# Retrieval loop of a streaming-encoder block: the second operand of the dots read from PSUM instead of SBUF

## The chip, the cores and the metric

One core of a Trainium2 chip runs the whole program in one launch. The metric is device time in microseconds, from the first to the last instruction and what little lies around them; lower is better. Three runs of the kernel before gave 2176.78, 2175.07 and 2172.28 us, median 2175.07. TensorE is the matrix engine, VectorE, ScalarE and GpSimd are the others that compute, SyncE only issues DMAs here. SBUF is the working memory (128 partitions), PSUM the small memory of 8 banks (128 x 512 float32 each) into which TensorE writes and which VectorE and ScalarE can read and write.

## The reference, cut to what matters

The block has two parts over 512 tokens of 1024 channels, all float32. The first (attention and a gated delta rule) isn't touched. The second, `peer`, picks for each token and each of 8 heads 16 experts out of 16384 and adds them up:

```python
def block(xb):                                   # 128 tokens at a time
    qy = (xb @ w_query).reshape(PEER_BLOCK, PEER_HEADS, 2, PEER_DQ // 2)
    ...                                          # scores, top 16 of 128 twice, top 16 of the 256 sums
    gates = jax.nn.softmax(top_s, axis=-1)
    u = expert_down[eidx]
    act = jax.nn.gelu(jnp.einsum('td,thkd->thk', xb, u).astype(jnp.float32), approximate=False)
    ve = expert_up[eidx]
    return jnp.einsum('thk,thkd->td', (gates * act).astype(xb.dtype), ve)
```

`xb` is the normalised, modulated row `h2` of each token. So every (token, head, expert) needs one row of 1024 numbers of `expert_down`, a dot product of it with the token's `h2`, and one row of `expert_up`, weighted by the result. The rows are data-dependent: 4 tiles of 128 tokens x 128 experts x 2 tables x 512 KB, 537 MB in all.

## The kernel before, in words

The tokens are four tiles of 128 (`NT` = 4, `HT` = 2). Tiles 0 and 1 are retrieved while the other work for tiles 2 and 3 goes on around them, in an order written out by a planner (`build_order`). Tiles 2 and 3 are retrieved afterwards in a rolled loop, and nothing else runs then. For a tile an "expert" is: the k-th choice of a head for all 128 tokens at once, one row for each partition. A head has 16 experts, a tile 128.

What each engine does in the loop, for an expert:

- GpSimd issues two gathers (L589, an indirect DMA of 128 rows of 4 KB; the row numbers lie in SBUF, `idx0` and `idx1`): the U row (from `peer_u`) into one of 8 U slots, the V row (from `peer_v`) into one of 8 V slots. The slots are parts of `pool_e` and of buffers that are done by then: `Vr` and `gT` for U, `qaug` for V. The order is u, u, v, v. Before a pair of U gathers it waits until the dots that read those slots are done (`dot_ready`), before a pair of V gathers until TensorE has used those slots (`e_free`), before a head until its row numbers are there (`idx_ready`).
- VectorE computes the dot (`dot`, L1350): one `scalar_tensor_tensor` that multiplies the U slot by `h2` and writes the sum into `dots`. The products overwrite the U slot. Both operands are in SBUF: the slot and `H2[:, t, :]`. Two experts later (`LAG`) it makes the diagonal of weights (`weigh`, L1327). After the dots 0, 3, 6 and 9 of a head it works on a quarter of the next head's top-16 choice (`choose`).
- ScalarE applies gelu to the dot (L903), and once a head the softmax's exponential (L898).
- TensorE multiplies the diagonal with the V row (`weighted`, L1767) and adds up in PSUM banks 6 and 7 (`BANK_Y`); the whole tile is summed there.

At the end of a tile ScalarE copies the two banks to `H2[:, t, :]` (`keep`, L927), clears them (`clear`, L915) and takes the root of the mean square (`root`, L948); VectorE scales, adds to `X` (`finish`, L1374 to L1377), and SyncE writes it out. The first of these, for tiles 0 and 1, stands between the planned part and the loop: ScalarE's stream has `keep`, `clear`, two `root`, VectorE's two `finish`, and then each has its loop.

Banks 0 to 4 of PSUM are used in turn by the matmuls of the planned part, bank 5 for attention's output. The last job in them is the scores of tiles 2 and 3 (`sc`), which ScalarE copies out (L892). In the loop these six banks are idle.

Of the kernel before, what the change touches and what calls it, by code (L numbers as in the profile page):

```python
# [24 lines left out]
S = 512  # L25
NT = S // P
HS = S // 2
HT = NT // 2
# [31 lines left out]
N_Q = 16  # L60
# [193 lines left out]
def hybrid_block(nc, x_rows, x_cols, c_cols, w_tiles, w_small, b_small, ada_cols, ada_rows, gains_cols,  # L254
# [4 lines left out]
    with ctx:  # L259
        def sb(name, shape, dt=F32):  # L260
            return ctx.enter_context(nc.sbuf_tensor(name, shape, dt))

        def sem(name):
            return ctx.enter_context(nc.semaphore(name))
# [29 lines left out]
        H2 = sb("H2", [P, NT, D])  # L294
# [72 lines left out]

        PS = ctx.enter_context(nc.psum_tensor("PS", [P, 8, S], F32))

        def bank(job):  # L370
            return PS[:, jobs[job][0], :]

# [51 lines left out]
        xroot_ready = sem("xroot_ready")  # L424
        x1_ready = sem("x1_ready")
        h2_ready = sem("h2_ready")
        idx_ready = sem("idx_ready")
        top_ready = sem("top_ready")
        gate_ready = sem("gate_ready")
# [18 lines left out]
        def wait_free(eng, job):  # L448

            eng.wait_ge(free[jobs[job][0]], jobs[job][1])  # L450
# [201 lines left out]
        def _(act):  # L652
# [12 lines left out]
            for k in range(KD):  # L665
                ins = act.mul(silu_cb[:, k, :], ones[:, :], silu_c[:, k:k + 1])
# [8 lines left out]
            def norm(u):  # L675
                wait_full(act, ("xsq", u))
                frees(act.activation(T1, bank(("xsq", u))[:, 0:HS], ACT.Sqrt, bias=eps[:, 0:1], scale=1.0 / D),
                      ("xsq", u))

                act.wait_ge(mod_cols, 2)  # L680
                for k in range(KD):
                    act.wait_ge(root_ready, KD * u + k + 1)
                    act.activation(hT[:, k, :], hT[:, k, :], ACT.Identity, bias=shift1[:, k:k + 1],
                                   scale=scale1[:, k:k + 1]).then_inc(h_ready, 1)
# [5 lines left out]
            def conv(u, c):  # L690

                pad = pads[c % 2]
                ps = bank(("conv", u, c))
                wait_full(act, ("conv", u, c))
                if c >= 2:

                    act.wait_ge(conv_ready, N_CONV * u + c - 1)
                if u:
                    act.copy(pad[:, 0:CONV - 1], tails[:, c, :])
                else:  # L700
                    act.mul(pad[:, 0:CONV - 1], ones[:, 0:CONV - 1], 0.0)
                    act.copy(tails[:, c, :], ps[:, HS - CONV + 1:HS])
                act.copy(pad[:, CONV - 1:], ps[:, 0:HS])
                frees(act.mul(gT[:, c, :], ps[:, 0:HS], convw[:, c, CONV - 1:CONV]), ("conv", u, c))
                if c >= 1:
                    conv_silu_of(u, c - 1)

            def gz(u, c):
                if c == 0:
                    conv_silu_of(u, N_CONV - 1)  # L710
                wait_full(act, ("gz", u, c))
                frees(act.activation(gzT[:, c, :], bank(("gz", u, c))[:, 0:HS], ACT.Silu), ("gz", u, c))

                if c < 2:
                    unit_squares(u, c)
# [196 lines left out]
            def clear():  # L912

                nothing = ones[:, 0:1].to_broadcast([P, S])
                act.mul(PS[:, BANK_Y, :], nothing, 0.0)  # L915
                act.mul(PS[:, BANK_Y + 1, :], nothing, 0.0).then_inc(y_zero, 1)

            def keep(t, static):

                if static:  # L920
                    act.wait_ge(y_whole, t + 1)
                    row = H2[:, t, :]
                else:
                    act.wait_ge(e_free, (t + 1) * (PH * TOPK) + LATER)
                    act.sem_inc(seen_act, 1)
                    row = H2[:, bass.ds(t, 1), :].rearrange("p a b -> p (a b)")
                act.copy(row[:, 0:S], PS[:, BANK_Y, :])  # L927
                act.copy(row[:, S:D], PS[:, BANK_Y + 1, :]).then_inc(y_out, 1)
                act.wait_ge(y_out, t + 1)
                if not static:  # L930
                    act.sem_inc(seen_act, 1)
# [19 lines left out]
            def sums(t):  # L951
# [17 lines left out]
                "choose": lambda h, part: gate_exp(h, h % 2) if part == 3 else None,  # L969
                "expert": gelu_pair,  # L970
            })
            keep(HT - 1, True)
            clear()
            for t in range(HT):
# [15 lines left out]
        def _(dve):  # L990
# [270 lines left out]
            def chain(ins):  # L1261

                dve.drain()  # L1263
# [46 lines left out]
            def gates(head, p):  # L1310

                dve.wait_ge(gate_ready, head + 1)
                chain(dve.reciprocal(gate[p][:, TOPK + 2:TOPK + 3], gate[p][:, TOPK + 1:TOPK + 2]))
                dve.tensor_scalar(wts[p][:, :], gate[p][:, 0:TOPK], gate[p][:, TOPK + 2:TOPK + 3], None,
                                  ALU.mult)
                dve.drain()

            def weigh(head, p, k):

                dve.wait_ge(gelu_ready, head * TOPK + (k + 1))  # L1320
                m = count_pe(head * TOPK + k) if isinstance(head, int) else k
                if not isinstance(head, int):

                    dve.wait_ge(e_free, head * TOPK + (k + 1 - NDG + LATER))
                elif m >= NDG:
                    dve.wait_ge(e_free, m + 1 - NDG)
                dve.tensor_scalar(diag[:, m % NDG, :], ident[:, :], acts[p][:, k:k + 1],  # L1327
                                  wts[p][:, k:k + 1], ALU.mult, ALU.mult).then_inc(diag_ready, 1)
# [19 lines left out]
            def dot(p, k, rows, h2):  # L1348

                dve.scalar_tensor_tensor(out=rows, in0=rows, scalar=1.0, in1=h2, op0=ALU.mult,  # L1350
                                         op1=ALU.mult, accum_out=dots[p][:, k:k + 1]).then_inc(dot_ready, 1)
# [19 lines left out]
            def finish(t, at_t):  # L1371

                dve.wait_ge(fss_ready, t + 1)
                chain(dve.reciprocal(stat[:, 44:45], stat[:, 36:37]))  # L1374
                chain(dve.scalar_tensor_tensor(out=at_t(H2), in0=at_t(H2), scalar=stat[:, 44:45],
                                               in1=mods[:, 3, :], op0=ALU.mult, op1=ALU.mult))
                dve.tensor_tensor(out=at_t(X), in0=at_t(X), in1=at_t(H2), op=ALU.add).then_inc(fin_ready, 1)  # L1377
                dve.drain()
# [13 lines left out]
                wait_free(dve, ("sc", 1, j))  # L1392
            for t in range(HT):
                finish(t, lambda tile: tile[:, t, :])
            with dve.Fori(HT, NT) as t:
                with dve.Fori(0, PH // 2) as b:
                    for p in range(2):
                        head = t * PH + b * 2 + p
                        ahead = t * PH + b * 2 + (p + 1 - HEADS)
                        gates(head, p)  # L1400
                        h2 = H2[:, bass.ds(t, 1), :].rearrange("p a b -> p (a b)")
                        for k in range(TOPK):
                            slot = k % U_SLOTS[1]
                            dve.wait_ge(u_landed[1][slot],
                                        head * (16 * TOPK // U_SLOTS[1]) + (k // U_SLOTS[1] + 1) * 16
                                        - HEADS * (16 * TOPK // U_SLOTS[1]))
                            dot(p, k, u_slots[1][slot], h2)
                            if k >= LAG[1]:
                                weigh(head, p, k - LAG[1])
                            if k % 3 == 0 and k // 3 < 4:  # L1410

                                choose(1, ahead % HEADS if p else ahead, 1 - p, k // 3)
                        for k in range(TOPK - LAG[1], TOPK):
                            weigh(head, p, k)
                finish(t, lambda tile: tile[:, bass.ds(t, 1), :].rearrange("p a b -> p (a b)"))
# [457 lines left out]
```

## Time and profile before

| | |
|---|---|
| median of three runs | 2175.07 us (2172.28 to 2176.78) |
| profiled execution: span, first to last instruction | 2172.1 us |
| TensorE matmul, weight load | 1742.9 us (80%), 1122.4 us (52%) |
| VectorE | 1431.1 us (66%) |
| ScalarE | 558.1 us (26%) |
| GpSimd | 1191.0 us (55%) |
| DMA moved | 653.16 MB, mean 301 GB/s |
| loop over tiles 2 and 3 | from about 1427 us to 2169 us |

A time of the profiled execution's own isn't given beside its span; the span is the figure that the rows add up to. The page in 40 equal slices of 54.3 us (tenths of each engine's time; PEclk is the granted clock of TensorE in tenths of full speed; GB/s what the DMA engines moved):

```profile
PE   7999999976878798787899868857777766777775
DVE  0523322037788878888878787877677768677675
ACT  1522221021355427512333031121111111112111
POOL 2000000007656577566577667667777776777775
PEclk8999999988989899898999989989988997889988
DMA  8443234429989798788899999999999998999996
```

The retrieval begins in the 10th slice. The loop is the part from the 27th slice on. PE is TensorE, DVE VectorE, ACT ScalarE, POOL GpSimd. The share of GpSimd counts its gathers (the time in which it makes the descriptors of an indirect DMA), not the sequencer's work between them. In a timeline a row has its start, its length and in brackets the idle time of its engine ahead of it, with what ended it; "issue" is idle time in which the engine waited for nothing that the profile shows.

### The profile page before, as it was taken

Reading aid. Unit: us, or ns where it says so; the run is one execution under the profiler, and the core shown is the slowest. Engines: PE = TensorE matmul, PEld = TensorE weight load, DVE = VectorE, ACT = ScalarE, POOL = GpSimd, SP = SyncE. Lnnn points to the kernel's source line nnn. Section 1 sums busy time; section 2 is a strip of 40 time slices with the busy share of each in tenths; the row PEclk is TensorE's granted clock in tenths of the full one; section 3 lists DMA queues with packets and bytes.
Section 4 is the critical chain, followed back from the end, with each engine's and each line's share of the span. In section 5 each row is a group of like instructions: output and inputs, shape, how many; then the busy total and the mean of one; then the engine's idle time right before and its main releaser. Section 6 shows DMA issues by size and latency. Waiting matters only on the chain. (4 is left out here: it accounts for less than half of the span.)

```text
span 2172.1 us, 23919 instructions
## 1 busy us (share of the span) xinstructions
PE 1742.9 (80%) x6788; PEld 1122.4 (52%) x6788; DVE 1431.1 (66%) x3407; ACT 558.1 (26%) x1222; POOL 1191.0 (55%) x1060
## 2 busy tenths in 40 slices
PE   7999999976878798787899868857777766777775
PEld 7888888864555475555666636522223322222222
DVE  0523322037788878888878787877677768677675
ACT  1522221021355427512333031121111111112111
POOL 2000000007656577566577667667777776777775
PEclk8999999988989899898999989989988997889988
DMA  8443234429989798788899999999999998999996
GB/s 295 130 139 119 79 117 136 146 87 355 399 280 330 281 407 316 250 299 275 294 409 394 408 326 404 379 344 366 368 358 365 382 366 333 371 368 371 360 380 242
DMA packets 178360, 653.16 MB, mean 301 GB/s; under 512 B 20096, under 2 KB 20304, under 8 KB 177504
## 3 DMA queue, kind: packets, MB, share of 16 engines
q0 software_dynamic: 148112, 541.77, 66.9%
q1 hardware_dynamic: 29952, 109.20, 14.5%
q8 instruction: 48, 0.79, 0.1%
q10 hardware_dynamic: 208, 1.08, 0.1%
q14 instruction: 40, 0.33, 0.0%
HBM read 649.84 MB, written 2.10 MB: 300 GB/s over the span
## 5 line engine op out<-in xcount | busy, mean ns | idle before, releaser
L1767 PE MATMUL PS<-pool_e,diag 128*128 128x512 f32 x1408 | 752.6, 677 | 324.9 <-DVE diag L1327 320.2
L589 POOL DMA_INDIRECT pool_e<-in_peer_u,idx x384 | 479.3, 1248 | 742.5 <-DVE idx L1306 473.2
L1767 PEld LDWEIGHTS PS<-pool_e,diag 128*128 128x128 f32 x1408 | 281.3, 212 | 710.2 <-issue 365.3
L589 POOL DMA_INDIRECT pool_e<-in_peer_v,idx x448 | 480.7, 1073 | 155.9 <-issue 125.6
L1350 DVE SCALAR_TENSOR_TENSOR pool_e<-pool_e,H 128x1024 f32<-128x1024 f32 x384 | 469.4, 1223 | 109.9 <-DMA pool_e<-in_peer_u,idx 97.9
L1481 PE MATMUL PS<-hT,ring 128*128 128x256 f32 x1792 | 407.1, 386 | 3.3 <-ACT hT L881 3.3
L1481 PEld LDWEIGHTS PS<-hT,ring 128*128 128x128 f32 x1792 | 348.3, 195 | 76.2 <-issue 29.7
L903 ACT ACTIVATE acts<-dots 128x1 f32<-128x1 f32 x256 | 51.4, 203 | 608.6 <-DVE pool_e L1350 299.6
L1327 DVE TENSOR_SCALAR diag<-ident,acts,wts 128x128 f32<-128x128 f32 x416 | 140.9, 345 | 3.7 <-ACT acts L909 3.6
L1350 DVE SCALAR_TENSOR_TENSOR gT<-gT,H 128x1024 f32<-128x1024 f32 x64 | 78.4, 1225 | 78.3 <-DMA gT<-in_peer_u,idx 77.1
L909 ACT ACT_TABLE_LOAD x59 | 75.7, 1283 | 184.5 <-DVE pool_e L1350 184.4
L1767 PE MATMUL PS<-qaug,diag 128*128 128x512 f32 x256 | 120.6, 615 | 0.0
L1454 PE MATMUL PS<-ring,Vr 128*128 128x128 f32 x768 | 99.8, 296 | 13.2 <-DMA ring<-in_w_tiles 7.9
L1454 PEld LDWEIGHTS PS<-ring,Vr 128*128 128x128 f32 x768 | 97.5, 211 | 15.0 <-DMA ring<-in_w_tiles 8.8
L1350 DVE SCALAR_TENSOR_TENSOR Vr<-Vr,H 128x1024 f32<-128x1024 f32 x64 | 78.3, 1224 | 40.1 <-DMA Vr<-in_peer_u,idx 39.5
L909 ACT ACTIVATE acts<-dots 128x2 f32<-128x2 f32 x128 | 26.1, 204 | 249.3 <-DVE pool_e L1350 248.6
L1767 PEld LDWEIGHTS PS<-qaug,diag 128*128 128x128 f32 x256 | 52.3, 204 | 69.9 <-issue 66.1
L589 POOL DMA_INDIRECT Vr<-in_peer_u,idx x64 | 76.5, 1195 | 19.5 <-issue 19.2
L589 POOL DMA_INDIRECT gT<-in_peer_u,idx x64 | 74.2, 1160 | 19.5 <-issue 19.5
L589 POOL DMA_INDIRECT qaug<-in_peer_v,idx x64 | 68.4, 1068 | 19.5 <-issue 17.7
L1343 DVE SCALAR_TENSOR_TENSOR scores<-pool_e,acts,scores 128x1024 f32<-128x1024 f32 x47 | 60.4, 1284 | 4.1 <-DMA pool_e<-in_peer_v,idx 2.5
L1343 DVE SCALAR_TENSOR_TENSOR H<-pool_e,acts,H 128x1024 f32<-128x1024 f32 x47 | 60.4, 1285 | 2.4 <-DMA pool_e<-in_peer_v,idx 0.8
(323 smaller groups left out, 1907.0 us busy)
## 6 DMA issues: line engine op xcount, KB each, us to landing
ring<-in_w_tiles SPq DMA_DIRECT2D x200, 512.0 KB, 4.5
pool_e<-in_peer_v,idx POOLq DMA_INDIRECT x448, 6.3
pool_e<-in_peer_u,idx POOLq DMA_INDIRECT x384, 6.5
hT<-in_x_cols SPq DMA_DIRECT2D x2, 1024.0 KB, 8.3
mods<-in_ada_rows POOLq DMA_DIRECT2D x1, 2048.0 KB, 11.5
out_x<-X SPq DMA_DIRECT2D x4, 512.0 KB, 6.5
scores<-in_gain_rows POOLq DMA_DIRECT2D x1, 1536.0 KB, 15.9
X<-in_x_rows POOLq DMA_DIRECT2D x1, 1024.0 KB, 19.1
```

Of the source, the lines that this page charges most:

```text
L589: pool.indirect_dma_start(out=slot, out_offset=None, in_=table, in_offset=bass.IndirectOffsetOnAxis(ap=idx_sb[p][:, k:k + 1], axis=0),).th ...
L903: act.activation(acts[p][:, k:k + 1], dots[p][:, k:k + 1], ACT.Gelu).then_inc(gelu_ready, 1)
L909: act.activation(acts[h % 2][:, k - 1:k + 1], dots[h % 2][:, k - 1:k + 1], ACT.Gelu).then_inc(gelu_ready, 2)
L1327: dve.tensor_scalar(diag[:, m % NDG, :], ident[:, :], acts[p][:, k:k + 1], wts[p][:, k:k + 1], ALU.mult, ALU.mult).then_inc(diag_ready, 1)
L1343: ins = dve.scalar_tensor_tensor(out=y, in0=v, scalar=acts[p][:, k:k + 1], in1=y, op0=ALU.mult, op1=ALU.add)
L1350: dve.scalar_tensor_tensor(out=rows, in0=rows, scalar=1.0, in1=h2, op0=ALU.mult, op1=ALU.mult, accum_out=dots[p][:, k:k + 1]).then_inc(dot ...
L1454: ins = pe.matmul(ps[:, j * P:(j + 1) * P], silu_cb[:, k, :], w[:, k, :], start=(k == 0), stop=(k == KD - 1))
L1481: ins = pe.matmul(dst, w[:, k, :], src[:, m, :], start=(m == 0), stop=(m == len(ks) - 1))
L1767: ins = pe.matmul(PS[:, BANK_Y + half, :], diag[:, tile, :], rows[:, half * S:(half + 1) * S], start=False, stop=False, skip_group_check=True)
```

## The change

ScalarE, between the planned part and `keep` of tile 1, copies `h2` of tiles 2 and 3 (four pieces of 128 x 512) into PSUM banks 0 to 3, once. It waits for the rows themselves and for the last score job of its own stream. VectorE, between `finish` of tiles 0 and 1 and its loop, waits for the copies. In the loop the dots read `h2` from these banks: for tile t the two neighbouring banks 2(t - 2) and 2(t - 2) + 1, in one instruction. All else stays; the products still go to the U slot in SBUF.

```diff
@@ hybrid_block @@
         PS = ctx.enter_context(nc.psum_tensor("PS", [P, 8, S], F32))
+
+        h2_bank = PS[:, 0:4, :]
...
+        h2_copied = sem("h2_copied")
@@ block.scalar, after follow({...}) @@
+            act.wait_ge(h2_ready, NT)
+            for t in range(HT, NT):
+                for half in range(2):
+                    wait_free(act, ("sc", 1, N_Q // 2 - 1))
+                    ins = act.copy(h2_bank[:, 2 * (t - HT) + half, :], H2[:, t, half * S:(half + 1) * S])
+                ins.then_inc(h2_copied, 1)
             keep(HT - 1, True)
             clear()
@@ block.vector @@
             for t in range(HT):
                 finish(t, lambda tile: tile[:, t, :])
+            dve.wait_ge(h2_copied, HT)
             with dve.Fori(HT, NT) as t:
                 with dve.Fori(0, PH // 2) as b:
                     for p in range(2):
...
-                        h2 = H2[:, bass.ds(t, 1), :].rearrange("p a b -> p (a b)")
+                        h2 = PS[:, bass.ds(t * 2 - 2 * HT, 2), :].rearrange("p a b -> p (a b)")
                         for k in range(TOPK):
...
                             dot(p, k, u_slots[1][slot], h2)
```

## Rows read from the trace of the kernel before

**Rows 1.** Stretches view, six heads of tile 2, six of tile 3.

```profile
1464.80:1736.80 272.00, 199.37 (x386) 78.65 (x386) 198.28 (x529) 41.02 (x123) 213.79 (x192) 0.90 0.98 368
1834.00:2107.00 273.00, 201.67 (x386) 78.54 (x385) 198.00 (x530) 40.90 (x123) 214.49 (x193) 0.89 0.98 370
```

**Rows 2.** Groups of GpSimd instructions, 1427 to 2151 us.

```profile
L589 POOL DMA_INDIRECT pool_e<-in_peer_v,idx x186 | 198.8, 1069 | 68.5 <-issue 51.2 <-PE PS L1767 17.3
L589 POOL DMA_INDIRECT pool_e<-in_peer_u,idx x124 | 144.5, 1166 | 40.9 <-issue 34.1 <-DVE pool_e L1350 3.4 <-PE PS L1767 3.4
L589 POOL DMA_INDIRECT Vr<-in_peer_u,idx x62 | 73.8, 1191 | 18.9 <-issue 18.6 <-PE PS L1767 0.3
L589 POOL DMA_INDIRECT gT<-in_peer_u,idx x63 | 72.6, 1152 | 19.2 <-issue 19.2
L589 POOL DMA_INDIRECT qaug<-in_peer_v,idx x64 | 68.4, 1068 | 19.5 <-issue 17.7 <-PE PS L1767 1.8
```

**Rows 3.** Waits of GpSimd, 1427 to 2151: us, times, longest.

```profile
POOL pool_e L589 <- PE PS L1767: 20.6, 29, 6.7
```

**Rows 4.** Timeline in the loop: start us, us, engine, line.

```profile
1602.78 1.22 DVE L1350 SCALAR_TENSOR_TENSOR pool_e<-pool_e,H 128x1024 f32<-128x1024 f32 x1 [1.76 <-DMA pool_e<-in_peer_u,idx]
1603.17 1.65 POOL L589 DMA_INDIRECT pool_e<-in_peer_u,idx  x1 [0.30 <-issue]
1606.15 1.23 DVE L1350 SCALAR_TENSOR_TENSOR pool_e<-pool_e,H 128x1024 f32<-128x1024 f32 x1
1606.38 1.81 POOL L589 DMA_INDIRECT pool_e<-in_peer_v,idx  x1 [0.30 <-issue]
```

**Rows 5.** Timeline, gathers beside VectorE instructions with a PSUM operand.

```profile
949.83 0.68 DVE L1193 TENSOR_TENSOR qaug<-qaug,PS 64x512 f32<-64x512 f32 x1 [0.78 <-PE PS L1669]
949.91 0.95 POOL L589 DMA_INDIRECT pool_e<-in_peer_v,idx  x1 [0.30 <-issue]
...
979.50 0.69 DVE L1159 TENSOR_TENSOR X<-PS,Vr 128x512 f32<-128x512 f32 x1 [0.20 <-PE PS L1566]
979.62 0.95 POOL L589 DMA_INDIRECT pool_e<-in_peer_v,idx  x1 [0.31 <-issue]
```

**Rows 6.** Groups of VectorE instructions: operand in PSUM, then all in SBUF.

```profile
L1241 DVE SCALAR_TENSOR_TENSOR H<-PS,stat,mods 128x512 f32<-128x512 f32 x8 | 5.6, 746 | 0.1
L1213 DVE SCALAR_TENSOR_TENSOR OBT<-OBT,gcols,pool_e 128x512 f32<-128x512 f32 x2 | 1.5, 752 | 0.1
```

**Rows 7.** Groups of VectorE instructions, 1427 to 2151 us.

```profile
L1350 DVE SCALAR_TENSOR_TENSOR pool_e<-pool_e,H 128x1024 f32<-128x1024 f32 x128 | 156.3, 1222 | 43.2 <-DMA pool_e<-in_peer_u,idx 39.8 <-issue 0.6
L1350 DVE SCALAR_TENSOR_TENSOR Vr<-Vr,H 128x1024 f32<-128x1024 f32 x64 | 78.3, 1224 | 40.1 <-DMA Vr<-in_peer_u,idx 39.5
L1350 DVE SCALAR_TENSOR_TENSOR gT<-gT,H 128x1024 f32<-128x1024 f32 x62 | 76.0, 1225 | 76.1 <-DMA gT<-in_peer_u,idx 74.8
L1301 DVE TENSOR_TENSOR work<-posf,iota 128x256 f32<-128x256 f32 x32 | 13.6, 426 | 2.4
```

**Rows 8.** DMA view, 1100 to 1200 us; slices of 2.5 us.

```profile
GB/s 410 406 410 415 408 408 410 413 408 403 413 408 406 408 411 405 410 367 360 344 395 408 418 413 408 405 406 293 406 416 403 369 393 416 415 410 411 406 413 403
DMA packets 10994, 40.08 MB, mean 401 GB/s; under 512 B 1222, under 2 KB 1222, under 8 KB 10989
pool_e<-in_peer_u,idx POOLq DMA_INDIRECT x30, 9.5
```

**Rows 9.** The same view, 1460 to 1740 us of the loop.

```profile
DMA packets 28337, 103.21 MB, mean 369 GB/s; under 512 B 3148, under 2 KB 3148, under 8 KB 28334
q0 software_dynamic: 28334, 103.17, 97.8%
pool_e<-in_peer_v,idx POOLq DMA_INDIRECT x74, 6.2
```

**Rows 10.** The timeline ahead of the loop, ScalarE.

```profile
1415.96 0.59 ACT L927 COPY H<-PS 128x512 f32<-128x512 f32 x1 [7.15 <-PE PS L1785]
1417.07 0.60 ACT L915 ACTIVATE PS<-ones 128x512 f32<-128x512 f32 x1
```

## The prediction

> **What bounds the kernel now.** The page's slices come first: they show a last third (1425 us on) in which TensorE and VectorE are 60 to 70% busy while the DMA engines show nines. That third is the rolled loop over tiles 2 and 3, which the change touches. The stretches view of it gives the steady pace: 192 gathers in 272 us, 193 in 273 [rows 1], that is 1.417 us for a gather of 128 rows of 4 KB (524,288 B), or 45.4 us for a head of 16 experts with its 32 gathers. VectorE works 198.3 of the 272 us and TensorE 199.4, so neither is the bound; the first dots wait for landings [rows 7]. Two candidates are left, and both look full: the DMA engines (97.8% busy [rows 9]) and GpSimd, which issues the gathers.
>
> GpSimd looks 78% busy, but the groups view shows what its idle time is: 499 gathers, 558.1 us of work, and ahead of nearly each one 0.30 us of "issue" [rows 2]. 558.1 + 499 x 0.30 = 708 us of a stretch of 724 us. What is left, some 16 us, is stalls at the starts of the two tiles: the 29 waits of the group on TensorE sum to 20.6 us, one alone is 6.7 us [rows 3], and the others are mostly the same 0.30 us. So GpSimd issues without a pause, and slots hardly ever hold it.
>
> Then its durations. A gather takes 0.95 us when nothing is in its way [rows 5]; the means of the loop are 1.07 to 1.19 us [rows 2]. The timeline says why: a dot runs from 1602.78 to 1604.00, the gather that starts at 1603.17 takes 1.65 us, so it ends 0.82 us after the dot; the next pair gives 1606.38 + 1.81 = 1608.19, and the dot ended at 1607.38: 0.81 us after [rows 4]. A gather that begins inside a dot stands still until the dot is over. Going through the loop, well over 200 of the 499 start inside a dot, and nearly all of these end 0.8 us after it. The dot reads both operands from SBUF. Where VectorE has one operand in PSUM, the gather that begins inside it takes 0.95 us although 0.60 and 0.57 us of the VectorE instruction are still to come [rows 5]; there are some ten such cases in the first half, none longer by that instruction. So I read the loop as bound by GpSimd's issue, and GpSimd's issue as held up by the dots.
>
> Whether the DMA engines could take more is shown elsewhere: from 1100 to 1200 us, with gathers and weight tiles together, they move 401 GB/s, most slices between 403 and 418, and a gather then lands 9.5 us after its issue, which is a queue [rows 8]. In the loop it is 369 GB/s and 6.2 us [rows 9]: no queue to speak of.
>
> **The change part by part.** The sum is made against the profiled execution, whose span is 2172.1 us; the lowest of the three times shown is 2172.28 and the median 2175.07, so what lies around the span is small, and I carry the difference over to the median.
>
> Added: four ScalarE copies of 128x512 into PSUM, ahead of the copy of tile 1's sums. The nearest row is ScalarE's clearing of a bank, 0.60 us, and before the copy of the sums ScalarE sits idle 7.15 us for TensorE [rows 10]. 4 x 0.60 = 2.4 us lies inside these 7.15: cost 0 (at most 2.4 if the idle time were gone). Their own waits (normalised rows, score copies) are for work done well before. The new wait of VectorE stands behind the output of tiles 0 and 1, which itself needs ScalarE's later instructions: already met, 0. The banks 0 to 3 are used by nothing after the last scores; the sums stay in 6 and 7.
>
> Changed: 256 dots of 128x1024, 1.22 us each [rows 7], now with the second operand in PSUM. Price of such a read: 746 ns for 128x512 with an operand in PSUM beside 752 ns with all in SBUF [rows 6], so from -0.01 us to, say, twice the duration (+1.22 us) if an instruction across two banks behaves unlike these; I take 0, by the row. The cover is VectorE's idle time, 73.7 us in 96 experts [rows 1], 0.77 us for each.
>
> Removed: the hold on GpSimd. Excess of the loop over 0.95 us: 558.1 - 499 x 0.95 = 84 us [rows 2]. Not all goes: five other instructions of a head read two SBUF operands (0.43 us each [rows 7], of which L1301 is two). What a hold costs grows with the square of its length: 80 x 0.43² against 254 x 1.22² is 4%. So 80 us of issue time goes and 4 stays: GpSimd would need 499 x (0.95 + 0.30) + 4 = 628 us where it needs 708, or 1.26 us a gather.
>
> What is late next: the DMA engines. At the plateau of about 408 GB/s a gather takes 1.285 us, at the mean of that stretch, 401, 1.307 us [rows 8]. Both are over 1.26, so the DMA engines set the pace by a hair; I take 1.30 us. 499 x 1.30 = 649 against 708: 59 us less. At the tile starts GpSimd fills its 16 slots while VectorE finishes a tile; it now fills them 16 x 0.12 = 1.9 us sooner and stands that much longer, twice: 4 us back. Net 55 us. Both ends of the unknown: GpSimd alone as the limit, 80 us; DMA engines that give nothing beyond today's rate, 0.
>
> At 1.30 us a gather a head takes 41.6 us; VectorE's 33 us of work (198.3 / 6) fits in it, and TensorE's 33.2.
>
> **Sum:** 2172.1 - 55 = 2117 for the span, 2175 - 55 = 2120 for the median.
>
> **Where the Trainium skill disagrees.** The gather of rows 4 reads its row numbers from SBUF and is held. The Trainium skill ("SBUF — State Buffer", Who interferes with whom) says two things of this: a VectorE instruction with two SBUF inputs contends with a GpSimd instruction that reads SBUF, but also, marked as inferred, that such an instruction leaves DMA issue alone, since descriptor generation needs the write interface. By the second the change would give nothing (that is rival D); rows 4 show the first. On the rate: the loop moves 369 GB/s, the earlier stretch 401. The Trainium skill ("DMA: Bandwidth & Descriptors", Where 436 GB/s comes from) gives about 358 GB/s as the share of HBM of a core and 368 as a cost-model figure. By these the loop stands at its roof already and the sum would be 0; rows 8 contradict both figures.
>
> **The rivals.**
> (A) The DMA engines are the bound already. For it: 97.8% busy [rows 9]. Against: 401 GB/s elsewhere [rows 8], no queue in the loop. If gathers alone can't be moved faster than full busy at today's cost, 708 x 2.2% = 16 us at best: 2159 to 2175.
> (B) Slots take the place of the hold. At 2.6 us an expert, a V slot comes round every 8 x 2.6 = 20.8 us. It is held for the landing (6.2 us, 9.5 with a queue [rows 8, 9]), two experts until its diagonal is made (5.2), a part of the top-k choice on VectorE (some 4) and TensorE (2): 17.4 to 20.7 us. So with a real queue GpSimd begins to stand. One stall of 1.5 us in each of 16 heads costs 24 of the 55: 2144. It could be 2138 to 2158.
> (C) Slower: the dot itself. If the two-bank PSUM read made it dearer, VectorE would be the bound from +0.77 us on. At twice the duration an expert takes 198.3/96 + 1.22 = 3.29 us instead of 2.83: 254 x 0.45 = 115 us more, 2290. Against: rows 6.
> (D) The change doesn't do what it says: the hold does not come from the second SBUF operand, but from VectorE's write to SBUF or its accumulator, which stay. Then 2175. Against: rows 5, where VectorE writes to SBUF too, though none has an accumulator.
>
> **How the numbers follow.** The forecast (DMA engines or GpSimd at 1.27 to 1.33 us a gather) has 0.68, own range 2103 to 2137; B 0.16; A 0.07; D 0.05; C 0.04. Likeliest: 2120. Range 2096 to 2158: from GpSimd alone as the limit (80 us) to the end of B. A measurement of this kernel can tell about 0.2%, 4.4 us. Faster: forecast, B, and most of A (0.05 of 0.07): 0.89; same: the rest of A and 0.04 of D, 0.06; slower: C and 0.01 of D, 0.05.
>
> **What would show it.** Right: gathers of the loop at 0.95 to 1.0 us in the mean, also those that begin inside a dot; dots still 1.22 to 1.3 us; loop at 395 to 410 GB/s; landing above 7 us; heads of 41 to 42.5 us; VectorE about 80% busy; new or longer GpSimd waits on TensorE if B has a part. The head of the loop at the same time as now, around 1427 us. Wrong: gathers still of 1.1 us (D), 370 GB/s with gathers of 0.95 us and a longer landing (A), dots over 1.9 us (C).

## The result, and the profile after

The changed kernel takes 2110.45 us in the median of six runs (2102.14 to 2113.26), the kernel before beside it 2173.68 (2168.3 to 2178.94): ratio 0.9688, 95% interval 0.9662 to 0.9714, or 63 us less. Forecast were 2120 us (55 less), range 2096 to 2158.

The page's slices after (one slice is 52.5 us): GpSimd and the DMA engines look hardly different from before.

```profile
PE   6999999976877798978889977876778776777786
DVE  1633322126878887898787888778787786877875
POOL 2000000005755567666567766776777775777774
DMA  8443333437988889877799999999999998999996
```

The rows that answer to those of before tell more. First the stretches of steady heads, as [rows 1]:

```profile
1459.00:1725.00 266.00, 208.43 (x420) 83.31 (x418) 212.07 (x574) 41.99 (x130) 197.16 (x209) 0.92 1.03 410
1794.00:2034.00 240.00, 183.51 (x377) 74.02 (x376) 193.28 (x521) 37.43 (x118) 178.84 (x190) 0.94 1.03 410
```

The DMA engines move 410 GB/s where it was 368 and 370. The groups of GpSimd in the loop, as [rows 2], and its waits, as [rows 3]:

```profile
L592 POOL DMA_INDIRECT pool_e<-in_peer_v,idx x186 | 177.2, 953 | 78.1 <-issue 44.0 <-PE PS L1777 31.4 <-DVE gT L1359 2.4
L592 POOL DMA_INDIRECT pool_e<-in_peer_u,idx x124 | 117.3, 946 | 45.0 <-issue 33.2 <-DVE pool_e L1359 7.5 <-PE PS L1777 2.7
L592 POOL DMA_INDIRECT qaug<-in_peer_v,idx x64 | 60.7, 948 | 19.5 <-issue 18.6 <-DVE pool_e L1359 0.6 <-PE PS L1777 0.3
L592 POOL DMA_INDIRECT gT<-in_peer_u,idx x63 | 59.7, 947 | 19.2 <-issue 18.3 <-DVE pool_e L1359 0.6 <-PE PS L1777 0.3
L592 POOL DMA_INDIRECT Vr<-in_peer_u,idx x62 | 58.7, 946 | 18.9 <-issue 15.5 <-PE PS L1777 3.4
```

```profile
POOL pool_e L592 <- PE PS L1777: 34.1, 42, 6.6
POOL pool_e L592 <- DVE pool_e L1359: 7.9, 2, 7.5
```

All means are 0.95 us now, where they were 1.07 to 1.19. 473.6 us of work instead of 558.1: 84.5 us are gone, the 4 I had left too. The waits for TensorE have grown from 20.6 us in 29 to 34.1 in 42, and one for VectorE is 7.5 us. The timeline shows two gathers that begin inside a dot, as [rows 4]:

```profile
1604.29 1.21 DVE L1359 SCALAR_TENSOR_TENSOR pool_e<-pool_e,PS 128x1024 f32<-128x1024 f32 x1
1605.25 0.95 POOL L592 DMA_INDIRECT Vr<-in_peer_u,idx  x1 [0.31 <-issue]
1605.68 1.21 DVE L1359 SCALAR_TENSOR_TENSOR pool_e<-pool_e,PS 128x1024 f32<-128x1024 f32 x1
1606.50 0.94 POOL L592 DMA_INDIRECT Vr<-in_peer_u,idx  x1 [0.30 <-PE PS L1777]
```

At 1605.25 the dot of 1604.29 has 0.25 us to go, at 1606.50 the dot of 1605.68 has 0.39; the gathers take 0.95 and 0.94 us. Counted in the trace, 197 gathers of the loop begin with more than 0.15 us of a dot still to go, and the longest of them takes 0.948 us. And the dots, as [rows 7], then the DMA view, as [rows 8] and [rows 9]:

```profile
L1359 DVE SCALAR_TENSOR_TENSOR pool_e<-pool_e,PS 128x1024 f32<-128x1024 f32 x128 | 155.5, 1217 | 24.8 <-DMA pool_e<-in_peer_u,idx 21.0 <-issue 1.1
L1359 DVE SCALAR_TENSOR_TENSOR gT<-gT,PS 128x1024 f32<-128x1024 f32 x64 | 78.0, 1218 | 62.0 <-DMA gT<-in_peer_u,idx 60.9
L1359 DVE SCALAR_TENSOR_TENSOR Vr<-Vr,PS 128x1024 f32<-128x1024 f32 x64 | 77.7, 1214 | 8.3 <-DMA Vr<-in_peer_u,idx 8.1
```

```profile
GB/s 410 409 409 410 410 407 410 410 410 409 409 408 410 410 410 411 410 409 409 410 410 409 411 409 409 410 409 410 410 409 410 411 410 409 409 410 410 409 411 409
DMA packets 28110, 102.39 MB, mean 410 GB/s; under 512 B 3120, under 2 KB 3120, under 8 KB 28107
q0 software_dynamic: 28107, 102.36, 102.6%
pool_e<-in_peer_v,idx POOLq DMA_INDIRECT x73, 8.1
```

Dots of 1.214 to 1.218 us: an operand in two PSUM banks costs nothing. The share of 102.6% adds up the times of the packets, so it can pass 100%. The DMA view shows what bounds the loop now: each slice of 6.25 us has 407 to 411 GB/s, and a gather lands 8.1 us after its issue (6.2 before). That is the plateau of [rows 8], now without a gap. At 410 GB/s a gather of 524,288 B takes 1.279 us, 32 of them 40.9 us; heads in the middle of a tile take 39.5 to 41.8 us, where they took 43.9 to 46.9.

The copies ahead of the loop, as [rows 10]:

```profile
1404.59 2.13 ACT L979 COPY PS<-H 128x512 f32<-128x512 f32 x4
1411.30 0.58 ACT L930 COPY H<-PS 128x512 f32<-128x512 f32 x1 [4.58 <-PE PS L1795]
```

They run from 1404.59 to 1406.72, and ScalarE still waits 4.58 us for TensorE after them. From the first softmax scaling of the loop (L1313 before, L1322 after) to the last output it is 1427.6 to 2169.1 us before, 741.5 us, and 1422.9 to 2097.2 after, 674.3 us: 67 us of the 72 between the two profiled executions lie in the loop. The other 5 lie ahead of it, where only the copies were added; over the traces of all the kernels here this first scaling comes anywhere between 1422.9 and 1431.3 us, and this execution is also the fastest of its six. So 67 us is what the change did to the loop, and 63 what the medians tell.

### The profile page after: what moved, and what is told of

The parts are those of the page before. It is cut to its first block and busy times, and to the rows that moved or that the text cites. A ratio compares the mean times of both kernels' runs of the same rounds, so it can differ in the third digit from the quotient of the medians.

```text
span 2100.2 us, 23924 instructions
## 1 busy us (share of the span) xinstructions
PE 1716.6 (82%) x6788; PEld 1115.2 (53%) x6788; DVE 1427.0 (68%) x3407; ACT 559.2 (27%) x1226; POOL 1111.6 (53%) x1060
## 5 line engine op out<-in xcount | busy, mean ns | idle before, releaser
L1777 PE MATMUL PS<-pool_e,diag 128*128 128x512 f32 x1408 | 734.0, 666 | 279.7 <-DVE diag L1336 270.2
L592 POOL DMA_INDIRECT pool_e<-in_peer_u,idx x384 | 457.6, 1192 | 738.3 <-DVE idx L1315 469.1
L592 POOL DMA_INDIRECT pool_e<-in_peer_v,idx x448 | 458.7, 1024 | 164.0 <-issue 118.3
L1359 DVE SCALAR_TENSOR_TENSOR pool_e<-pool_e,H 128x1024 f32<-128x1024 f32 x256 | 313.2, 1223 | 70.5 <-DMA pool_e<-in_peer_u,idx 62.7
L1359 DVE SCALAR_TENSOR_TENSOR pool_e<-pool_e,PS 128x1024 f32<-128x1024 f32 x128 | 155.5, 1217 | 24.8 <-DMA pool_e<-in_peer_u,idx 21.0
L1359 DVE SCALAR_TENSOR_TENSOR gT<-gT,PS 128x1024 f32<-128x1024 f32 x64 | 78.0, 1218 | 62.0 <-DMA gT<-in_peer_u,idx 60.9
L1359 DVE SCALAR_TENSOR_TENSOR Vr<-Vr,PS 128x1024 f32<-128x1024 f32 x64 | 77.7, 1214 | 8.3 <-DMA Vr<-in_peer_u,idx 8.1
L592 POOL DMA_INDIRECT Vr<-in_peer_u,idx x64 | 61.4, 959 | 19.5 <-issue 16.1
L592 POOL DMA_INDIRECT gT<-in_peer_u,idx x64 | 61.3, 958 | 19.5 <-issue 18.6
L592 POOL DMA_INDIRECT qaug<-in_peer_v,idx x64 | 60.7, 948 | 19.5 <-issue 18.6
```

The lines of the kernel that those rows point to most:

```text
L592: pool.indirect_dma_start(out=slot, out_offset=None, in_=table, in_offset=bass.IndirectOffsetOnAxis(ap=idx_sb[p][:, k:k + 1], axis=0),).th ...
L1777: ins = pe.matmul(PS[:, BANK_Y + half, :], diag[:, tile, :], rows[:, half * S:(half + 1) * S], start=False, stop=False, skip_group_check=True)
```

## The experiments

Eight kernels, each timed beside the kernel before. My theory: the dots' second SBUF operand held GpSimd, whose issue was the bound; now the DMA engines are. The rivals: the DMA engines were the bound before; the copies or PSUM as such help; the port of the second operand matters, whatever the first is.

**The copies alone.** From the changed kernel:

```diff
-                        h2 = PS[:, bass.ds(t * 2 - 2 * HT, 2), :].rearrange("p a b -> p (a b)")
+                        h2 = H2[:, bass.ds(t, 1), :].rearrange("p a b -> p (a b)")
```

> The copies and both waits are in, the dots of the loop read SBUF as before. Theory (the gain comes from the dots' second SBUF operand no longer holding GpSimd, the copies are hidden): the same as before, 2174 us within 5, gathers of the loop 1.12 us in the mean. Rival (something of the gain is the copies or the new order of the start): any part of the 63 us.

2176.14 us against 2178.51: ratio 0.999 (0.9969 to 1.0012). The gathers of its loop are as long as before, for example (1431 to 2155 us):

```profile
L592 POOL DMA_INDIRECT pool_e<-in_peer_v,idx x186 | 197.7, 1063 | 67.8 <-issue 50.6 <-PE PS L1777 17.2
L592 POOL DMA_INDIRECT pool_e<-in_peer_u,idx x124 | 143.6, 1158 | 41.3 <-issue 33.5 <-DVE pool_e L1359 4.1 <-PE PS L1777 3.7
```

The copies and waits cost and bring nothing; the gain is in the reads.

**Every second head from PSUM.**

```diff
-                        h2 = PS[:, bass.ds(t * 2 - 2 * HT, 2), :].rearrange("p a b -> p (a b)")
+                        h2 = (H2[:, bass.ds(t, 1), :] if p else PS[:, bass.ds(t * 2 - 2 * HT, 2), :]).rearrange("p a b -> p (a b)")
```

> Every second head of the loop reads its rows from SBUF, the others from PSUM. Theory: the hold is 80 us over 16 heads, so half of it, 40 us, comes back; heads from SBUF run at 1.42 us a gather as before, heads from PSUM at 1.28, since the DMA engines take no more: mean 1.35, 499 x 0.07 = 35 us under before, 2138 us (2132 to 2144). Gathers that start in a dot of a PSUM head take 0.95 us, in one of an SBUF head up to 2. Rival (the gathers hold back through something that stays as long as any dot reads SBUF, or the gain is all from one part of the loop): near 2173 or near 2110.

2135.0 us, ratio 0.98 (0.9765 to 0.9835), 43.5 us under the 2178.51 of the kernel before beside it (35 expected from 2173). Stretches of both tiles:

```profile
1470.00:1730.00 260.00, 197.68 (x388) 78.37 (x386) 198.83 (x531) 41.00 (x124) 201.52 (x193) 0.91 1.01 389
1850.00:2060.00 210.00, 158.02 (x312) 62.84 (x311) 159.57 (x431) 34.48 (x102) 161.85 (x159) 0.90 1.00 393
```

389 and 393 GB/s, midway between before and after. The total hold between 1440 and 2100 us is 39.8 us, where the kernel before has 82.4 in its stretch: half. It follows the heads too: 12 heads in the middle of the tiles take 46.3, 40.6, 44.4, 41.5, 43.5, 41.5 and 44.2, 41.8, 43.4, 41.7, 44.0, 41.9 us in turn. The gathers tell it one by one. Of those that begin with more than 0.15 us of a dot to go, the 100 in dots with the operand in PSUM take 0.945 us in the mean and 0.948 at most, the 111 in dots that read SBUF alone take 1.24 to 1.45 us in the mean, by slot, and up to 1.99. So the dose sets the effect, head by head.

**The operands swapped.**

```diff
-                            dot(p, k, u_slots[1][slot], h2)
+                            dve.scalar_tensor_tensor(out=u_slots[1][slot], in0=h2, scalar=1.0, in1=u_slots[1][slot],
+                                                     op0=ALU.mult, op1=ALU.mult,
+                                                     accum_out=dots[p][:, k:k + 1]).then_inc(dot_ready, 1)
```

> As the changed kernel, but the two operands of the loop's dots have changed places: first the row in PSUM, second the gathered slot in SBUF. Theory (it takes two SBUF operands to hold GpSimd): as the changed kernel, 2110 us within 5, all gathers 0.95 us. Rival (it is the second operand's read port, whatever the first is): the hold is back, gathers 1.12 us, 2173 us.

2109.24 us, ratio 0.9682 (0.9649 to 0.9715), as the changed kernel. A gather that begins in such a dot:

```profile
1603.08 1.22 DVE L1417 SCALAR_TENSOR_TENSOR Vr<-PS,Vr 128x1024 f32<-128x1024 f32 x1
1603.91 0.95 POOL L592 DMA_INDIRECT pool_e<-in_peer_u,idx  x1 [0.30 <-issue]
```

The dot has 0.39 us to go, the gather takes 0.95 us. It isn't the place of the operand: for this instruction one in PSUM is enough, first or second.

That two SBUF operands are needed for a hold is not so for every instruction of VectorE. The copy that starts a head's choice reads one SBUF tile, and in the changed kernel a gather that begins inside it is still held:

```profile
1502.64 0.29 DVE L1282 COPY work<-kaug 128x256 f32 x1
1502.70 1.04 POOL L592 DMA_INDIRECT Vr<-in_peer_u,idx  x1 [0.30 <-issue]
```

It ends 0.81 us after the copy. Such cases are few (4 in the copies of the loop, mean 1.01 us).

**A quarter of the bytes taken away, before.** The V rows of the loop are 2 KB, rows and instructions as many as ever (TensorE then uses the half row twice; these lines are left out):

```diff
-                gather(peer_v, p, k, v_slots[u][slot], v_landed[u][slot])
+                if u:
+                    gather(peer_v.rearrange("e (a d) -> (e a) d", a=2), p, k, v_slots[u][slot][:, 0:S], v_landed[u][slot])
+                else:
+                    gather(peer_v, p, k, v_slots[u][slot], v_landed[u][slot])
```

> The kernel before, but the V gathers of the loop fetch 2 KB a row instead of 4 (same number of rows and instructions; the sums of tiles 2 and 3 use the first half twice and rows of the table's first half, so the result of these tiles isn't the reference's): a quarter of the loop's bytes is gone. Theory (GpSimd's issue was the bound before): the time stays, 2165 to 2175 us, the DMA rate falls to some 280 GB/s, gathers land earlier. Rival (the DMA engines were the bound, 97.8% busy): 708 us of loop shrink until VectorE is the bound at some 36 us a head, 2173 - 120 = 2050 us or so, and at least 60 us less.

2202.36 us against 2178.51: ratio 1.0099 (1.0065 to 1.0133), slower by 24 us with less to move. The DMA view from 1480 to 1740 us and two groups of GpSimd from 1440 to 2160:

```profile
DMA packets 19571, 68.76 MB, mean 264 GB/s; under 512 B 2790, under 2 KB 2790, under 8 KB 19569
q0 software_dynamic: 19569, 68.74, 81.8%
pool_e<-in_peer_v,idx POOLq DMA_INDIRECT x66, 4.5
```

```profile
L589 POOL DMA_INDIRECT pool_e<-in_peer_v,idx x182 | 206.8, 1136 | 59.5 <-issue 51.2 <-PE PS L1770 8.3
L589 POOL DMA_INDIRECT pool_e<-in_peer_u,idx x122 | 156.1, 1280 | 39.0 <-issue 31.4 <-PE PS L1770 4.9 <-DVE pool_e L1353 2.4
```

264 GB/s at 81.8% busy, a V gather lands in 4.5 us, and the time has not come down: the DMA engines were not the bound before, although 97.8% busy. I had expected no change, though, and it is 1% more. GpSimd's gathers have become longer: 1.136 and 1.280 us for what was 1.069 and 1.166 [rows 2]. Counted in the trace from 1440 to 2150 us, 228 of 477 gathers start inside a dot with more than some 0.13 us of it to go (before 223 of 485, to 2140 us), but each is held 0.44 us in the mean instead of 0.35. The hold is 105 us instead of 82: 23 us more, where 24 are measured. So what a hold costs depends on where in the dot the gathers begin, and the trace shows that this has moved: all that start inside a dot do so 0.65 us after its start in the mean, before 0.77. That the earlier landings moved it is only argued: the dots start when a row lands, and GpSimd's rhythm follows the dots.

**The same after the change** (same edit on the changed kernel), timed together with the two below.

> The changed kernel with V gathers of 2 KB a row in the loop (the sums of tiles 2 and 3 aren't the reference's): a quarter of the loop's bytes gone. Theory (after the change the DMA engines are the bound at 410 GB/s, with GpSimd only 0.03 us a gather behind them): the loop gains just these 0.03 us, 499 x 0.03 = 15 us, and stops at GpSimd's 1.25 us a gather: 2095 us (2088 to 2104), 32 gathers in 40.0 to 40.3 us, no wait of GpSimd for TensorE in the middle of a head. Rival (GpSimd or the V slots are the bound after the change as well): 2110, the same. Second rival (the DMA engines were the only bound of both kernels): far less, 2050.

2096.99 us (2094.67 to 2101.73), ratio 0.9647 (0.9582 to 0.9712); against the 2108 and 2110 us of the other two, whose loop is that of the changed kernel and whose runs lie between 2105.55 and 2114.86, it is 11 to 13 us less. The whole times alone would not settle it, since two of the six runs of the changed kernel itself lie at 2102.14 and 2102.50; the loop does: from its first softmax scaling to the last output it takes 663.3 us, and 673.1 to 674.7 in the four kernels with the changed loop. Stretches:

```profile
1470.00:1710.00 240.00, 192.41 (x384) 76.24 (x382) 196.44 (x525) 40.26 (x122) 182.40 (x190) 0.91 0.89 311
1800.00:2020.00 220.00, 170.07 (x345) 67.05 (x344) 179.42 (x481) 35.89 (x111) 166.99 (x175) 0.93 0.89 311
```

311 GB/s at 0.89: the DMA engines have room again, and the loop gains only what GpSimd's own pace gives, heads in the middle of a tile of 40.2 us in the mean instead of 40.9, and none of GpSimd's waits in the middle of a tile is left. So after the change the DMA engines are the bound, with GpSimd 2% behind; and the same edit, which cost 24 us before, now helps.

**Tiles 0 and 1 as well, and its control.** The rows of the current tile in banks 4 and 5, three banks in turn for the other jobs; the control differs from it in the one line of the dot:

```diff
@@ both kernels @@
-TURN, BANK_O, BANK_Y = 5, 5, 6
+BANKS, FEW, BANK_O, BANK_Y = (0, 1, 2, 4, 5), 3, 3, 6
...
             def sums(t):
+                act.wait_ge(h2_ready, t + 1)
...
+                for half in range(2):
+                    ins = act.copy(h2_now[:, half, :], H2[:, t, half * S:(half + 1) * S])
+                ins.then_inc(h2_copied, 1)
@@ e6_all_tiles only @@
-                dot(h % 2, k, u_slots[0][slot], H2[:, h // PH, :])
+                dot(h % 2, k, u_slots[0][slot], h2_now.rearrange("p a b -> p (a b)"))
```

> The changed kernel, and the dots of tiles 0 and 1 too read their rows from PSUM (banks 4 and 5, filled when a tile begins; the matmul jobs of that part have three banks in turn instead of five). Theory: from 490 to 1423 us GpSimd isn't the bound, VectorE is over 80% busy and has only 4 U slots; the hold there (1.2 us a gather instead of 0.95) lies on the way from a free slot to the next dot, so a part of it comes back: 2090 us (2070 to 2115), if the fewer banks cost nothing; gathers of 0.95 us in the first part as well. Rival (the hold is hidden there, the banks cost): 2110 or more.

> As the run before in this call, banks and copies and waits alike, but the dots of tiles 0 and 1 read SBUF. It tells the price of three banks in turn from the gain of the reads: theory 2110 to 2125 us, so 0 to 15 us for the banks. The difference of the two runs is what the hold costs in the first part: theory 20 us or more, rival under 5.

2108.34 us, ratio 0.9698 (0.9631 to 0.9765), and the control 2109.98, ratio 0.9702 (0.9637 to 0.9767). No difference, and no price for the banks that these intervals could tell. The groups of GpSimd from 500 to 1400 us, first with the reads from PSUM, then the control:

```profile
L599 POOL DMA_INDIRECT pool_e<-in_peer_u,idx x248 | 294.2, 1186 | 275.8 <-DVE pool_e L1374 234.3 <-issue 41.5
L599 POOL DMA_INDIRECT pool_e<-in_peer_v,idx x249 | 245.4, 986 | 85.9 <-issue 71.4 <-PE PS L1794 14.6
```

```profile
L599 POOL DMA_INDIRECT pool_e<-in_peer_u,idx x250 | 324.2, 1297 | 225.5 <-DVE pool_e L1374 174.0 <-issue 51.5
L599 POOL DMA_INDIRECT pool_e<-in_peer_v,idx x250 | 267.3, 1069 | 84.3 <-issue 71.0 <-PE PS L1794 13.2
```

The gathers need 539.6 us instead of 591.5, 52 less, the time stays, and the waits of U gathers for a dot grow from 174.0 to 234.3 us. There GpSimd waits for VectorE, and a hold inside a wait costs nothing. My theory of a share on the path was wrong; the rival (hidden there) holds. Nor did the gathers of this part come down to 0.95 us (1.186 and 0.986). Of the 70 us of hold that are left, 63 are those of gathers that begin inside VectorE's own weighted additions (L1367, 128 x 1024, 1.28 us), which still read two SBUF operands; this doesn't touch the comparison.

**Shorter dots, all in SBUF.** The kernel before with:

```diff
-                            dot(p, k, u_slots[1][slot], h2)
+                            dot(p, k, u_slots[1][slot][:, 0:S], h2[:, 0:S])
```

> The kernel before, but the dots of the loop take only the first 512 of the 1024 elements (both operands in SBUF, so the result of tiles 2 and 3 isn't the reference's). The bytes and the gathers are all there. Theory (what a hold costs grows with the square of the dot's length, and the hold is the whole of it): a dot of 0.69 us instead of 1.22 leaves 80 x 0.32 = 26 us of hold, GpSimd needs 499 x 1.25 + 4 + 26 = 654 us instead of 708: 54 us less, 2120 us (2112 to 2132), gathers 1.00 to 1.01 us in the mean. Rival (it is PSUM as such that helps, or the hold doesn't depend on the length of the dot): gathers still 1.1 us, 2165 us or more.

2118.74 us, ratio 0.9721 (0.9663 to 0.978), 54 us less. The DMA view from 1460 to 1700 us, and two groups of GpSimd:

```profile
DMA packets 26409, 96.18 MB, mean 401 GB/s; under 512 B 2935, under 2 KB 2935, under 8 KB 26406
```

```profile
L589 POOL DMA_INDIRECT pool_e<-in_peer_v,idx x186 | 185.6, 998 | 65.5 <-issue 44.5 <-PE PS L1767 17.4 <-DVE pool_e L1350 3.4
L589 POOL DMA_INDIRECT pool_e<-in_peer_u,idx x124 | 127.1, 1025 | 41.4 <-issue 33.5 <-DVE pool_e L1350 4.2 <-PE PS L1767 2.4
```

Without PSUM, most of the gain is there. The hold between 1440 and 2080 us is 29 us (26 + 4 expected) at 401 GB/s. The shorter dots also free VectorE, but VectorE was not the bound, and the 53 us by which the hold has fallen account for the 54. It is the hold that costs, and it grows faster than the dot's length: 0.57 of the length leaves 0.35 of it.

**All kernels side by side.** Worked out from the traces: the hold is what the last 499 gathers take over 499 x 0.95 us, the loop is the time from its first softmax scaling to the last output.

| kernel | hold, us | loop, us |
|---|---|---|
| before | 84 | 741.5 |
| copies alone | 86 | 741.1 |
| fewer bytes, before | 110 | 763.5 |
| every second head | 41 | 700.7 |
| short dots | 31 | 686.5 |
| changed | 0 | 674.3 |
| operands swapped | 0 | 673.1 |
| changed, fewer bytes | 5 | 663.3 |

As long as some hold is left, the loop follows it nearly one for one: 26 us more hold is 22 us more time, 43 less is 41 less, 53 less is 55 less. Only the loop of the changed kernel, and the like one of the swapped, falls short: 84 us of hold are gone and 67 us of time. It runs at 410 GB/s throughout, and with fewer bytes 11 of the missing 17 us come back. (Of the 5 us in the last row some 2 are no hold: gathers that nothing holds take 0.954 us there instead of 0.945.)

## Why the prediction was right

By its own steps:

- *GpSimd's issue is the bound, the DMA engines aren't.* Right: a quarter fewer bytes brought nothing, whatever the 97.8% of [rows 9] suggest, and shorter dots gave 54 us.
- *The dots hold the gathers; with one operand in PSUM they don't.* Right, also in the two-bank form. "Stands still until the dot is over" was not quite it: of the last 499 gathers of the kernel before, those that begin in the last 0.13 us of a dot are not held by it, and the others end 0.82 us after it (but for three that begin with the dot, within 0.06 us of its start, and take 0.94 us). So the first 0.13 us of a gather run beside the dot, and the rest waits. The Trainium skill ("SBUF — State Buffer", Who interferes with whom) states that a VectorE instruction with two SBUF inputs contends with a GpSimd instruction that reads SBUF, and that one with at most one SBUF input doesn't, outside VectorE's 2-port modes; the changed and the swapped kernel agree for the dot, in both orders of the operands. Its inference that such an instruction leaves DMA issue alone does not hold for these gathers: of the 82 us of hold before, 78 are those of gathers that begin inside a dot. No run here shows whether it is the reading of the row numbers that is held.
- *80 of the 84 us go.* The work fell by 84.5. The holds by other instructions are still there (gathers of up to 1.19 us), but they sum to 2 us and not 4, since only 6 gathers begin inside L1310 with more than 0.15 us to go, where 32 did so before (the same instruction, L1301). And an unhindered gather takes 0.945 us, so 499 x 0.95 had counted some 2.5 us too many, which hid them.
- *Copies and new wait: 0. Dots: 0.* Right: 0.999 (0.9969 to 1.0012), and 1.214 to 1.218 us.
- *The DMA engines come next, at 1.30 us a gather.* The mechanism was right, the size was off: between 1.285 (plateau) and 1.307 (mean) I took nearly the mean, though its dips to 293 and 344 GB/s [rows 8] are not part of it: with a steady supply there are none. Measured is the plateau, 410 GB/s, 1.279 us: 499 x 0.021 = 10 us. The loop gave 67 us where 55 were forecast, 12 more: these 10, and 1 of the next step.
- *4 us back at the tile starts.* The large waits there were 6.7, 3.4 and 5.7 us and are 6.6, 7.5 and 4.7: 3 us.
- *Rival B.* GpSimd does stand once in most heads, some 1.35 us, for a V slot. It costs nothing, since the queue in front of the DMA engines does not run dry: they stay at 410 GB/s. The stall follows from their bound: with fewer bytes it is gone.
- *Rival A* falls with the run of fewer bytes and with 410 GB/s. The Trainium skill ("DMA: Bandwidth & Descriptors", Where 436 GB/s comes from) gives 358 GB/s as a core's half of what a memory stack has for two cores, and 368 as a cost-model figure. The measured 410 GB/s lie above both; but only one core runs here, so the prediction's word that its rows contradict the figures goes too far for the first. No run here has both cores at work. *C* and *D* fall with the dots' and the gathers' durations.

## What to carry to other kernels

An engine that shows 78% busy can be full: add the fixed gap ahead of each of its instructions before calling it idle. A resource at 98% can still not be the bound: its rate where it has a queue (here 410 GB/s, landing after 8 to 9.5 us) tells more than its share. And where a VectorE instruction with two SBUF operands (here `scalar_tensor_tensor`) meets a GpSimd stream of gathers that is itself the bound, put the operand that stays into idle PSUM banks; where GpSimd waits for something else, the same 52 us of hold are worth nothing.

## What the runs showed that was not expected

Fewer bytes made the kernel before slower, by 1.0% (0.65 to 1.33%), since about as many gathers began inside the dots as before but earlier in them, and were held 0.44 instead of 0.35 us each. So where GpSimd's issue is the bound, less data to move can cost time. That it was the landings that changed this phase is argued, not shown. Open is also why in the kernel before more gathers start inside a dot than the dots' share of the time would give (243 of 485, where dots run 43% of the time), while with the short dots the two agree (126 of 480, 26%).
